# A stick-breaking attention layer on eight cores: the q and gate projection of two pairs in one pass, 512 columns wide

## What was changed

- `w_qg` is laid out by "duos" of two pairs (q, gate, q, gate of both), so that one projection gives 512 columns for two pairs. `project_qg(d, u)` has four pieces of 6 matmuls; there are 4 duos in place of 8 pairs. All four 128-column parts come in one copy (`copy_qg`), and `turn_qg` writes the transposes over the projected columns in the same PSUM bank.
- `turn_qg` (TensorE) and `q_read` (ScalarE, VectorE) are steps of their own; the sigmoid of the gate is written to `silu` in place.
- The K weights of a pair are split in two halves (`k_split`), the first as soon as TensorE is through with the first half of the K weights before (`k_used`).
- V tiles are two pieces of 12 matmuls; the steps are ordered anew. In the last stage, the second and third score chunks of pair 7 stand ahead of the first two `out` steps, and the residual's split and two splits of the output weight stand before `k` 6. Output weights 0 and 1 now use the columns of q and gate. The ring takes the slot whose last use is oldest.

```diff
-    steps += [("v_both", 0, 0), ..., ("qg", 0, 0), ("qg", 0, 1), *split(1, QG_), ("v", 0, 2), ("turn_qg", 0, 0),
...
+    steps += [("v_both", 0, 0), ("v_read", 0, 0), ("v_read", 0, 1), ("qg", 0, 0), ("qg", 0, 1), *qg_splits(0, 2, 3),
+              *tile(0, 2), ("qg", 0, 2), ("qg", 0, 3), ("v", 0, (3, 0)), ("turn_qg", 0, 0), ("q_read", 0, 0), ("v", 0, (3, 1)),
...
+    steps += [("k", 2, (0, 0)), ("qg", 1, 2), ("qg", 1, 3), *values(0), ("gate", 0, 0), ("k", 2, (0, 1)), ("k_read", 2, 0),
...
+    steps += [("z", 2, 1), ("k", 3, (0, 0)), ("z", 2, 2), *qg_splits(2, 0, 1), ("k", 3, (0, 1)), ("k_read", 3, 0),
+              *turn(2, 0), ("turn_qg", 3, 0), ("q_read", 3, 0), ("k", 3, (1, 0)), *turn(2, 1, 2), ("split_w", 1, (V_, 1)),
+              ("qg", 2, 0), ("qg", 2, 1), k_split(4, 0), *qg_splits(2, 2), ("k", 3, (1, 1)), ("k_read", 3, 1),
+              *qg_splits(2, 3), *values(2), ("gate", 2, 0), k_split(4, 1), ("z", 3, 0)]
+    steps += [("qg", 2, 2), ("z", 3, 1), ("qg", 2, 3), ("z", 3, 2), ("split_w", 1, (V_, 2)), ("k", 4, (0, 0)),
...
-    steps += [("qg", 7, 0), ("z", 6, 1), ("qg", 7, 1), ("z", 6, 2), ("split_wo", 3, 0), ("k", 7, (0, 0)),
-              ("k", 7, (0, 1)), ("k_read", 7, 0), *turn(6, 0), ("turn_qg", 7, 0), ("split_wo", 4, 0), ("k", 7, (1, 0)),
-              *turn(6, 1, 2), ("z", 7, 0), ("k", 7, (1, 1)), ("split_wo", 5, 0), ("k_read", 7, 1), ("res", 0, 0)]
-    steps += [("values", 6, 0), ("values", 6, 1), ("out", 0, 0), ("out", 1, 0), ("z", 7, 1), ("z", 7, 2), ("o_read", 6, 0),
-              ("o_read", 6, 1), ("gate", 6, 0), ("out", 0, 1), ("out", 1, 1), ("out", 2, 0), ("out", 2, 1), *turn(7, 0, 1),
+    steps += [("z", 6, 1), ("k", 7, (0, 0)), ("z", 6, 2), ("k", 7, (0, 1)), ("k_read", 7, 0), *turn(6, 0),
+              ("turn_qg", 7, 0), ("q_read", 7, 0), ("split_wo", 4, 0), ("k", 7, (1, 0)), *turn(6, 1, 2), ("z", 7, 0),
+              ("k", 7, (1, 1)), ("k_read", 7, 1), ("split_wo", 5, 0)]
+    steps += [("values", 6, 0), ("values", 6, 1), ("z", 7, 1), ("z", 7, 2), ("o_read", 6, 0), ("o_read", 6, 1),
+              ("gate", 6, 0), ("out", 0, 0), ("out", 1, 0), ("out", 0, 1), ("out", 1, 1), ("out", 2, 0), ("out", 2, 1), *turn(7, 0, 1),
...
-            def project_qg(p, piece):
-                if piece == 0:
-                    if p == 0:
+            def project_qg(d, u):
+                if u == 0:
+                    if d == 0:
                         pe.wait_ge(x_lo_done, KT + 2)
                     else:
-                        pe.wait_ge(qg_copied, p)
-                        pe.wait_ge(qg_split, p)
-                wait_split(pe, QG_, p, piece)
-                for k in range(piece * KT // 2, (piece + 1) * KT // 2):
+                        pe.wait_ge(qg_split, 2 * d)
+                wait_split(pe, QG_, d, u)
+                for n in range(2):
+                    k = 2 * u + n
+                    start = UNITS[QG_][u % 2].start + n * 4 * P
                     for product in range(3):
                         x = (own_hi, own_hi, own_lo)[product][:, k, :]
-                        w = (w_hi, w_lo, w_hi)[product][:, 2 * k * P:2 * (k + 1) * P]
-                        last = k == KT - 1 and product == 2
-                        mm = nc.tensor.matmul(ps[:, GB, 0:2 * P], x, w, start=(k == 0 and product == 0), stop=last)
-                if piece == 1:
-                    mm.then_inc(qg_done, 1)
+                        w = (w_hi, w_lo, w_hi)[product][:, start:start + 4 * P]
+                        mm = nc.tensor.matmul(ps[:, GB, :], x, w, start=(k == 0 and product == 0),
+                                              stop=(k == KT - 1 and product == 2))
+                mm.then_inc(qg_done, 1)
...
             def w_high(n, part, u):
                 wait_raw(act, part, n, u)
-                if part == QG_ and n:
-                    act.wait_ge(qg_done, n)
+                if part == QG_ and (n or u > 1):
+                    act.wait_ge(qg_done, UNIT_COUNT[QG_] * n + u - 1)
+                elif part == K_ and n > FIRST and u == 0:
+                    act.wait_ge(k_used, n - FIRST)
...
             def sigmoids(p, c):
                 act.wait_ge(z_done, n + 1)
-                if p and c == 0:
-                    act.wait_ge(turned, CHUNKS * p)
+                if p:
+                    act.wait_ge(turned, CHUNKS * (p - 1) + c + 1)
```

More of the change, by code:

```diff
@@ L52 @@
 UNITS = tuple(tuple(slice(a, a + DM) for a in range(whole.start, whole.stop, DM)) for whole in W_COLS)
+UNIT_COUNT = (4, 2, 4)
+K_HALF = DM // 2
+DUOS = PAIRS // 2
 PIECE_STARTS = (0, 2, 4)
@@ L95, in split, with k_split, qg_splits, v_tile @@
     def split(n, part):
-        return [("split_w", n, (part, u)) for u in range(len(UNITS[part]))]
+        return [("split_w", n, (part, u)) for u in range(UNIT_COUNT[part])]
+    def k_split(n, u):
+        return ("split_w", n, (K_, u))
+    def qg_splits(d, *units):
+        return [("split_w", d, (QG_, u)) for u in units]
     def turn(p, *chunks):
         return [(step, p, i) for i in chunks for step in ("turn_w", "turn_read")]
+    def v_tile(g, kt):
+        return [("v", g, (kt, piece)) for piece in (0, 1)]
@@ L101, in tile @@
     def tile(g, kt):
-        return [("v", g, kt), ("v_read", g, kt)]
+        return [*v_tile(g, kt), ("v_read", g, kt)]
     first_v = split(0, V_)
     steps = [("first", 0, 0), *first_v[:3], ("k_read", 0, 0), ("k_read", 0, 1), first_v[3], ("own", 0, 0),
[L106 to L123, removed]
@@ L139, in schedule @@
-    steps += [("values", 6, 0), ("values", 6, 1), ("out", 0, 0), ("out", 1, 0), ("z", 7, 1), ("z", 7, 2), ("o_read", 6, 0),
-              ("o_read", 6, 1), ("gate", 6, 0), ("out", 0, 1), ("out", 1, 1), ("out", 2, 0), ("out", 2, 1), *turn(7, 0, 1),
+             *qg_splits(0, 0, 1), *split(2, K_)]
+    steps += [("v_both", 0, 0), ("v_read", 0, 0), ("v_read", 0, 1), ("qg", 0, 0), ("qg", 0, 1), *qg_splits(0, 2, 3),
+              *tile(0, 2), ("qg", 0, 2), ("qg", 0, 3), ("v", 0, (3, 0)), ("turn_qg", 0, 0), ("q_read", 0, 0), ("v", 0, (3, 1)),
+              ("v_read", 0, 3), *qg_splits(1, 0, 1), ("z", 0, 0), ("z", 0, 1), ("turn_qg", 1, 0), *v_tile(0, 4),
+              ("k_read", 1, 0), ("v_read", 0, 4), ("z", 0, 2), ("k_read", 1, 1), ("q_read", 1, 0), *tile(0, 5),
+              *turn(0, 0), ("z", 1, 0), ("z", 1, 1), *tile(0, 6), *turn(0, 1), ("z", 1, 2), ("qg", 1, 0), ("qg", 1, 1),
+              *turn(0, 2), *v_tile(0, 7), *qg_splits(1, 2, 3), ("v_read", 0, 7)]
@@ new lines, in schedule @@
+    steps += [("k", 2, (0, 0)), ("qg", 1, 2), ("qg", 1, 3), *values(0), ("gate", 0, 0), ("k", 2, (0, 1)), ("k_read", 2, 0),
+              ("turn_qg", 2, 0), ("q_read", 2, 0), *turn(1, 0), ("k", 2, (1, 0)), *turn(1, 1, 2),
+              ("split_w", 1, (V_, 0)), k_split(3, 0), ("k", 2, (1, 1)), ("k_read", 2, 1), *values(1), ("gate", 1, 0),
+              k_split(3, 1), ("z", 2, 0)]
+    steps += [("z", 2, 1), ("k", 3, (0, 0)), ("z", 2, 2), *qg_splits(2, 0, 1), ("k", 3, (0, 1)), ("k_read", 3, 0),
+              *turn(2, 0), ("turn_qg", 3, 0), ("q_read", 3, 0), ("k", 3, (1, 0)), *turn(2, 1, 2), ("split_w", 1, (V_, 1)),
+              ("qg", 2, 0), ("qg", 2, 1), k_split(4, 0), *qg_splits(2, 2), ("k", 3, (1, 1)), ("k_read", 3, 1),
+              *qg_splits(2, 3), *values(2), ("gate", 2, 0), k_split(4, 1), ("z", 3, 0)]
@@ new lines, in schedule @@
+    steps += [("qg", 2, 2), ("z", 3, 1), ("qg", 2, 3), ("z", 3, 2), ("split_w", 1, (V_, 2)), ("k", 4, (0, 0)),
+              ("k", 4, (0, 1)), ("k_read", 4, 0), *turn(3, 0), ("turn_qg", 4, 0), ("q_read", 4, 0), ("k", 4, (1, 0)),
+              *turn(3, 1, 2), ("split_w", 1, (V_, 3)), ("k", 4, (1, 1)), ("k_read", 4, 1), *values(3), ("gate", 3, 0),
+              *split(5, K_), ("z", 4, 0)]
+    steps += [*v_tile(1, 0), ("z", 4, 1), ("z", 4, 2), ("v_read", 1, 0), *qg_splits(3, 0, 1), *tile(1, 1), *tile(1, 2),
+              *turn(4, 0, 1), *tile(1, 3), *turn(4, 2), ("turn_qg", 5, 0), ("q_read", 5, 0), ("k", 5, (0, 0)),
+              ("k", 5, (0, 1)), ("k_read", 5, 0), ("k", 5, (1, 0)), ("k", 5, (1, 1)), ("k_read", 5, 1), *split(6, K_),
+              ("qg", 3, 0), ("qg", 3, 1), *qg_splits(3, 2, 3), *tile(1, 4), ("z", 5, 0), ("z", 5, 1), *tile(1, 5),
+              ("z", 5, 2), ("qg", 3, 2), ("qg", 3, 3), *v_tile(1, 6), ("res", 0, 0), ("split_wo", 0, 0), ("v_read", 1, 6),
+              ("turn_qg", 6, 0), ("q_read", 6, 0), *v_tile(1, 7), ("split_wo", 1, 0), ("v_read", 1, 7)]
@@ new lines, in schedule @@
+    steps += [("k", 6, (0, 0)), *values(4), ("gate", 4, 0), ("split_wo", 2, 0), ("k", 6, (0, 1)), ("k_read", 6, 0),
+              *turn(5, 0), ("k", 6, (1, 0)), *turn(5, 1, 2), k_split(7, 0), ("split_wo", 3, 0), ("k", 6, (1, 1)),
+              ("k_read", 6, 1), *values(5), ("gate", 5, 0), k_split(7, 1), ("z", 6, 0)]
+    steps += [("z", 6, 1), ("k", 7, (0, 0)), ("z", 6, 2), ("k", 7, (0, 1)), ("k_read", 7, 0), *turn(6, 0),
```

(105 more changed lines are left out.)

17 lines of the change are left out of this document (4 added, 13 removed).

## The computation

```python
proj = jnp.einsum('bsd,de->bse', x, w_in)          # x 1024x1024, w_in 1024x4096
q, k, v, g = jnp.split(proj, 4, axis=-1)
for each block of queries:                          # stick_breaking_attention
    z = jnp.einsum('bhqd,bhkd->bhqk', qb, kb) * 64 ** -0.5
    past = key index < query index
    log_1mb = jnp.where(past, jax.nn.log_sigmoid(-z), 0.0)
    rev_cs = lax.cumsum(log_1mb, reverse=True)
    w = jnp.where(past, jnp.exp(jax.nn.log_sigmoid(z) + rev_cs - log_1mb), 0.0)
    o = jnp.einsum('bhqk,bhkd->bhqd', w, vb)
y = jnp.einsum('bse,ed->bsd', o * jax.nn.silu(g), w_out)
out = layer_norm(2 ** 0.25 * x + y, ln_g, ln_b)     # all in float32
```

## The kernel as it stood

| | |
|---|---|
| time, median of 2 runs | 272.42 us (272.37 to 272.47) |
| time of the profiled execution | 271.86 us |
| its span, slowest core (core 7) | 269.9 us (cores: 269.0 to 269.9) |
| granted TensorE clock, cores | 0.990 to 0.993 |
| PE busy | 257.8 us (96%) |
| PEld (weight loads) busy | 219.0 us (81%) |
| DVE busy | 172.0 us (64%) |
| ACT busy | 135.3 us (50%) |
| POOL busy | 26.7 us (10%) |
| chain that ended last | PE 82%, DVE 8%, DMA 3%, issue 2%, ACT 2% |

### Its profile

One profiled execution on the slowest core, in us unless ns is written; L12 is line 12 of the kernel. 1 busy time (PEld: TensorE's weight loads), 2 busy tenths in 40 slices (PEclk: granted clock), 3 DMA queues, 4 the chain that ended last, 5 costly groups with the idle time before them and its releaser, 6 DMA issues.

```text
span 269.8 us, 3566 instructions; the slowest of 8 cores (269.0 to 269.9 us)
## 1 busy us (share of the span) xinstructions
PE 257.8 (96%) x1344; PEld 219.0 (81%) x1344; DVE 172.0 (64%) x254; ACT 135.3 (50%) x252; POOL 26.7 (10%) x38
## 2 busy tenths in 40 slices
PE   8899999999999999999989999999999999999890
PEld 8668888889888979889878888888888889888670
DVE  0346684458747467997998744313492458999875
ACT  2464755345543357767757342303353367487430
POOL 1440000000000020402203100000000023200200
PEclk9999999999999999999999999999999999999996
DMA  4999983400310052244274204002002222242702
GB/s 92 281 344 244 325 290 109 155 0 2 86 72 0 2 155 78 80 108 125 78 169 145 78 2 155 0 0 63 17 1 78 80 66 89 80 141 94 233 2 78
DMA packets 8944, 28.34 MB, mean 105 GB/s; under 512 B 992, under 2 KB 1888, under 8 KB 8928
## 3 DMA queue, kind: packets, MB, share of 16 engines
q1 hardware_dynamic: 8928, 28.12, 34.7%
HBM read 27.59 MB, written 0.52 MB: 104 GB/s over the span
## 4 chain that ended last, share of the span: by engine, by line
PE 82%; DVE 8%; DMA 3%; issue 2%; ACT 2%; SPq 1%; DVEq 0%; ACTq 0%
PE ps L503 28%; PE ps L449 26%; PE ps L540 7%; PE ps L617 5%; PE ps L580 4%; PE ps L519 4%; DMA x_raw<-in_xT 3%; PE ps L596 3%; PE ps L632 2%; DVE keep L897 2%; DVE w_lo L850 1%; DVE wt L919 1%; SPq L392 1%; DVE take L905 1%; DVE y L989 1%
## 5 line engine op out<-in xcount | busy, mean ns | idle before, releaser
L449 PE MATMUL ps<-x_hi,w_hi 128*128 128x512 f32 x112 | 43.8, 401 | 1.1 <-ACT x_hi L675 1.1
L503 PE MATMUL ps<-w_hi,x_hi 128*128 128x512 f32 x112 | 44.1, 394 | 0.0
L503 PE MATMUL ps<-w_hi,x_lo 128*128 128x512 f32 x112 | 43.7, 390 | 0.0
L503 PE MATMUL ps<-w_lo,x_hi 128*128 128x512 f32 x112 | 43.6, 390 | 0.0
L449 PE MATMUL ps<-x_hi,w_lo 128*128 128x512 f32 x112 | 42.6, 391 | 0.0
L449 PE MATMUL ps<-x_lo,w_hi 128*128 128x512 f32 x112 | 42.5, 391 | 0.1
L897 DVE TENSOR_TENSOR_SCAN keep<-keep,first 128x512 f32<-128x512 f32 (+1 forms) x24 | 30.4, 1266 | 4.2 <-ACT take L758 4.2
L675 ACT ACTIVATE vv<-ps 128x512 fp32r<-128x512 f32 x16 | 9.6, 600 | 42.8 <-PE ps L503 42.5
L675 ACT ACTIVATE w_hi<-w_raw 128x1024 fp32r<-128x1024 f32 (+2 forms) x27 | 26.6, 992 | 7.0 <-DMA w_raw<-in_w_k 3.5
L850 DVE TENSOR_TENSOR w_lo<-w_raw,w_hi 128x1024 fp32r<-128x1024 f32 x17 | 21.3, 1263 | 11.2 <-ACT w_hi L675 11.0
L912 DVE TENSOR_TENSOR vv<-ps,vv 128x512 fp32r<-128x512 f32 x16 | 11.0, 691 | 27.3 <-ACT vv L675 27.2
(11 more groups left out here) (104 smaller groups left out, 455.6 us busy)
## 6 DMA issues: line engine op xcount, KB each, us to landing
w_raw<-in_w_qg SPq DMA_DIRECT2D x9, 512.0 KB, 4.4
w_raw<-in_w_out SPq DMA_DIRECT2D x8, 512.0 KB, 3.4
x_raw<-in_xT SPq DMA_DIRECT2D x7, 512.0 KB, 7.5
third_raw<-in_w_qg SPq DMA_DIRECT2D x5, 512.0 KB, 5.7
w_raw<-in_w_v SPq DMA_DIRECT2D x4, 512.0 KB, 5.9
w_raw<-in_w_k SPq DMA_DIRECT2D x4, 512.0 KB, 3.4
v_raw<-in_w_v SPq DMA_DIRECT2D x3, 512.0 KB, 11.8
qg_raw<-in_w_qg SPq DMA_DIRECT2D x2, 512.0 KB, 14.2
```

What stands on the lines that cost most here:

```text
L449: mm = nc.tensor.matmul(ps[:, bank, :], w, x, start=(k == 0 and product == 0), stop=last)
L503: mm = nc.tensor.matmul(ps[:, PROJ[kt % 2], :], x, w, start=(k == 0 and product == 0), stop=(k == KT - 1 and product == 2))
```

## Forecast, written ahead of the run

The prediction took TensorE, busy 96% of the span, to bound the kernel: 272.4 - 1.0 (width) - 1.1 (last-stage wait) - 0.6 (other two waits) + 0.5 (new waits) = 270.2 us, range 268.8 to 271.9 us.

## Timing with the edit

The kernel now needs 0.71% more time.

| | before | after |
|---|---|---|
| time, median | 272.59 us | 274.58 us |
| ratio, 95% interval | | 1.0071 (1.0046 to 1.0096) |
| time of the profiled execution | 271.86 us | 274.04 us |
| spans of the cores | 269.0 to 269.9 us | 270.3 to 272.0 us |
| granted TensorE clock, cores | 0.990 to 0.993 | 0.989 to 0.996 |

The change made the kernel slower by 0.7%, about 2 us; 270.2 us had been forecast. Intervals, ratios and counts of cores leave out executions in which a whole die ran slower; for the two experiments with two or three such executions among five, the profiled execution is given in place of a median.

What follows compares the result with a forecast made beforehand.

Steps and rivals of the forecast that it cites:

- The width: q and gate projection on TensorE: 96 wide matmuls, about 21.8 us, replace 192 narrow ones, about 22.9 us; saves about 1.0 us.
- The wait in the last stage: TensorE's longest wait for VectorE before transposes, 1.2 us: earlier scores, residual's split moved and output matmuls as cover save 1.1 us.
- The other two waits before transposes: 1.2 us together, where VectorE has splits, q's low parts and scans in a row; rearranged splits save about 0.6 us.
- New waits: Rounds 3 and 7, no projection between first and second score chunks: TensorE may wait for K's low parts, costing 0.5 us.
- strongest way to the other side: VectorE falls behind in rounds 3, 4 and 7; six waits of about 0.8 us eat all savings, giving 274 us.

## Afterwards

### Why the prediction was wrong

The main cause of the slower time: in round 3, the stretch from the values of pair 1 to those of pair 2, the change took 2.9 us of projection out from between the first score chunk and the first transposes (10.0 us apart before, 7.1 us after), while VectorE's queue stayed as long. TensorE stood still for 1.85 us, and on two of the eight cores of the profile its granted clock then fell to half for some microseconds. With 2.0 us of VectorE's work cut there (the low parts of two weight splits) and nothing else, the kernel took 272.42 us, ratio 0.9973 (0.9941 to 1.0006) to the kernel before, where the change as made took 274.58 us, ratio 1.0071; round 3 went from 21.3 to 22.9 us, by core, down to 19.3 us on all cores. (Rounds 4 and 7 below are the stretches that end with the values of pairs 3 and 6.)

Point by point:

- **The width, 1.0 us off.** Right: the 192 matmuls of 256 columns took 22.9 us, the 96 of 512 columns about 21.9 us.
- **The wait in the last stage, 1.1 us off** for earlier scores, the residual's split gone from there and more matmuls as cover. Right: the stage from the values of pair 6 to the last matmul went from 19.20 to 18.05 us. The reason was only half told. With the scores moved forward alone, in the kernel before, the stage took 19.13 us, because TensorE then waited 0.86 us for K's low parts behind a split of the output weight, which the prediction did not count.
- **The other two waits before transposes, 0.6 us off.** The one in round 4 (0.88 us idle) went, which brought 1.0 us there; the other (0.27 us, at 100 us) stayed. More than forecast.
- **New waits, 0.5 us on. This step failed.** The losses were 2.7 us in round 3, 0.9 us in the stretch up to the first values and 0.4 us in round 7, 4.0 us in all; only those of round 3 are traced to their cause. The prediction saw that the projection had left rounds 3 and 7, but looked for the wait at K's low parts before the second score chunk. It came later, at the low parts of the transposes: VectorE, which takes its work in order, had three scans and 2.4 us of weight splits ahead of them, and no gap from 111 to 122 us. The sum that was not made, from the first scores of round 3 on: TensorE needs that low part after 11.0 us of its own work, and VectorE has it after 12.8 us; before the change these were 13.8 and 13.6 us. In words, the prediction named VectorE falling behind as its strongest way to the other side and gave it too little weight. That its 274 us came near the measured 274.58 us is luck: it rested on six waits of 0.8 us in rounds 3, 4 and 7 that use up all the savings, and by its own terms it adds up to about 274.6 us (272.4 less 2.7, plus 4.8 to 5). What came was one wait of 1.85 us, one of 0.35 us and smaller ones, savings of 3.2 us that were made, and the clock.
- **The clock was missing.** On cores 1 and 4 of the profile it fell to the lower level behind the wait, and the twelve wide matmuls that follow took 4.4 us in place of 2.9. These two cores took 22.9 us for round 3, 1.5 us more than the others, and had the longest spans. In each of twenty executions of the changed kernel at least one core had a mean granted clock of 0.989 or less; with the wait filled by 12 matmuls that nobody reads it was 2 in 10, and the time was 273.95 us although work had been added.

The sum over the medians of the stretches: 1.0 us (width) + 1.15 us (last stage) + 1.0 us (round 4) won, 4.0 us lost, so 0.8 us slower; the whole of the median core is 1.0 us longer. The slowest core has the 1.5 us of the clock's fall besides: its span went from 269.9 to 272.0 us, the 2 us that were measured.

The Trainium skill, in its page "TensorE: Matmul & The Clock Gate", section "What's actually happening", says that the clock is gated between two levels by how busy the engine has lately been, and that the phase of this is free-running. The trace agrees as far as two levels and a fall behind a standstill go: a wait of the same 1.85 us brought the granted clock to 0.60 and 0.57 over 4 us on two cores and left it at 1.00 on six. That the phase is what picks the cores, no run here shows. The Trainium skill also says, in its page "Perfetto Trace Analysis", section "Tensor Engine Instruction (MATMUL, LD_WEIGHTS)", that VectorE's queue is strictly first in, first out; the trace agrees, with 2.4 us of splits run in front of the 0.68 us operation for which TensorE stood still.

One more attempt shows why the order is hard to mend. With the two weight splits moved behind q's low parts, and the two projection pieces that use them behind K's last piece, round 3 took 18.65 us, as before the change, but round 4 took 24.38 us in place of 18.70. Splits done later free their raw buffers later: ScalarE waited 3.26 us for the next load, TensorE 2.8 to 4.0 us for what follows from it, and on seven of eight cores the clock fell behind that. The one core without the fall took 21.69 us.

Open: what each of the two moved splits brings in the last stage, and which of the first stretch's waits (the largest costs about 0.4 us, before the first scores at 59 us) are due to the common projection. Neither was tried, and neither was the wide projection with the steps around it left as they were before, so the runs do not say how much of the loss an order fitted to it could have avoided.

### What to carry to other kernels

When work moves along an engine that is the bottleneck, count at every handover what each engine has to do between the two steps, before and after. Work taken out between a producer's start and a consumer's question was cover, and taking it out uncovers the wait; 2.9 us of cover was worth 2.7 us here, against 1.0 us from the better shape. Where a schedule also hands out buffers, check the loads too before moving a step later.

### What the runs showed of the hardware

- A standstill of 1.85 us of a TensorE that was busy before and after was enough for its granted clock to fall to 1.2 GHz for some microseconds, but only on some cores: two of eight in the profile. In twenty executions of the changed kernel 52 of 160 cores had a mean granted clock of 0.989 or less, and each execution had at least one; the kernel before, whose longest standstill behind the start is 1.2 us, had 3 of 136. Since the slowest of eight cores counts, a fall on a few of them is enough to be paid.
- Longer standstills went with more falls, in one profile each: none of the sixteen cores that stood still for 1.2 to 1.4 us (the kernel before in its last stage, and the changed kernel with the two splits moved, in round 3), two of eight at 1.85 us, one of six at 2.0 to 2.6 us (the splits moved, in round 4), seven of eight at 2.8 to 4.0 us (the projection moved as well).
- Filling such a wait with matmuls that nobody reads made a slower kernel faster: 273.95 us against 274.58 us (0.8 us between the means, give or take 0.6).
- Halving the number of matmuls at the same columns brought 1.0 us of 22.9: 0.119 us from start to start for 256 columns, 0.2275 us for 512.
